# Layer 0's sample batches in another order on three engines

**Profiler page.** How to read it: one execution, slowest core, us unless ns; L and a number is a source line. 1 busy time by engine, 2 the same in 40 slices (tenths; PEclk the granted TensorE clock), 3 DMA queues, 4 the chain that set the end, 5 groups by cost and what they waited for, 6 DMA issues and landing times.

```text
span 1369.8 us, 18996 instructions
## 1 busy us (share of the span) xinstructions
PE 1193.8 (87%) x6635; PEld 602.1 (44%) x6636; DVE 475.4 (35%) x1035; ACT 337.6 (25%) x773; POOL 47.5 (3%) x81
## 2 busy tenths in 40 slices
PE   7998888887859999999589798898949999999856
PEld 3445666664433333333246445655433333333323
DVE  1012555552431111111444499366161111111263
ACT  1112444543011111211112414645011111211110
POOL 1200000000000000000100000000100000000100
PEclk9999999999959999999889999999958999999978
DMA  9935699979507799999541734334724979999721
GB/s 333 354 138 185 235 372 339 374 279 360 189 33 306 311 389 425 426 427 421 175 155 32 243 120 137 98 112 187 301 93 171 405 299 426 425 422 426 286 74 38
DMA packets 97278, 360.29 MB, mean 263 GB/s; under 512 B 17024, under 2 KB 35488, under 8 KB 75952
## 3 DMA queue, kind: packets, MB, share of 16 engines
q1 hardware_dynamic: 88528, 328.79, 61.6%
q0 software_dynamic: 5984, 21.59, 4.8%
q10 hardware_dynamic: 2688, 8.91, 1.7%
HBM read 341.48 MB, written 17.78 MB: 262 GB/s over the span
## 4 chain that ended last, share of the span: by engine, by line
PE 68%; DVE 10%; DMA 7%; SPq 5%; issue 5%; ACT 4%; DVEq 0%; POOL 0%; POOLq 0%; ACTq 0%
PE PS L871 15%; PE PS L597 13%; PE PS L892 7%; PE PS L844 6%; DMA ring<-in_moe_w_up 5%; PE PS L1019 4%; PE PS L1000 3%; PE PS L722 2%; PE PS L685 2%; PE PS L672 2%; SPq L360 2%; SPq L449 2%; PE PS L853 2%; PE PS L874 1%; PE PS L881 1%
## 5 line engine op out<-in xcount | busy, mean ns | idle before, releaser
L871 PE MATMUL PS<-ring,QKV 128*64 128x512 f32 (+1 forms) x512 | 231.2, 600 | 7.2 <-ACT QKV L1333 4.1
L874 PE MATMUL PS<-ring,QKV 128*64 128x512 f32 (+1 forms) x512 | 231.1, 600 | 0.0
L1333 ACT ACTIVATE QKV<-PS 128x512 f32<-128x512 f32 (+5 forms) x180 | 95.1, 528 | 399.2 <-PE PS L844 109.3
L597 PE MATMUL PS<-ring,XT 128*64 128x256 f32 (+1 forms) x576 | 150.6, 482 | 3.6 <-DMA ring<-in_a_w_in 2.9
L871 PEld LDWEIGHTS PS<-ring,QKV 128*64 128x64 f32 (+1 forms) x512 | 71.7, 142 | 153.1 <-issue 148.2
L892 PE MATMUL PS<-ring,QKV 128*64 128x512 f32 (+1 forms) x512 | 123.8, 598 | 0.0
L844 PE MATMUL PS<-X,QKV 128*64 128x512 f32 x432 | 103.6, 615 | 15.1 <-issue 15.1
L597 PEld LDWEIGHTS PS<-ring,XT 128*64 128x64 f32 (+1 forms) x576 | 71.1, 162 | 83.1 <-issue 73.0
L2004 DVE TENSOR_TENSOR QKV<-QKV,PS 64x512 f32<-64x512 f32 (+1 forms) x32 | 21.8, 680 | 233.8 <-ACT QKV L1508 233.8
L2009 DVE COPY QKV<-PS 64x512 f32<-64x512 f32 (+1 forms) x32 | 22.2, 693 | 189.1 <-PE PS L892 189.1
L1000 PE MATMUL PS<-ring,XT 128*128 128x512 f32 (+1 forms) x256 | 75.3, 509 | 7.7 <-ACT XT L1333 7.7
(11 more groups left out here) (311 smaller groups left out, 1304.5 us busy)
## 6 DMA issues: line engine op xcount, KB each, us to landing
ring<-in_moe_w_gate SPq DMA_DIRECT2D x32, 2048.0 KB, 12.1
ring<-in_moe_w_up SPq DMA_DIRECT2D x32, 2048.0 KB, 16.2
ring<-in_moe_w_down SPq DMA_DIRECT2D x32, 2048.0 KB, 14.1
ring<-in_cache_a_k SPq DMA_DIRECT2D x64, 512.0 KB, 6.0
ring<-in_cache_a_v SPq DMA_DIRECT2D x64, 512.0 KB, 5.7
ring<-in_a_w_in SPq DMA_DIRECT2D x5, 2048.0 KB, 25.5
ring<-in_ple_gate_w SPq DMA_DIRECT2D x4, 2048.0 KB, 13.2
ring<-in_cache_b_k SPq DMA_DIRECT2D x64, 128.0 KB, 2.0
```

The source lines that it names most:

```text
L597: ins = pe.matmul(PS[p0:p1, banks[u % 4], 0:c1 - c0], rows_of(k, t), wt[:, k, c0:c1], start=(k == 0), stop=(k == KD - 1))
L871: ins = pe.matmul(PS[0:m, 0, :], XE[:, k, 0:m], wg[:, k, :], start=(k == 0), stop=(k == KD - 1))
L874: ins = pe.matmul(PS[p1:p1 + m, 1, :], XE[:, k, 0:m], wu[:, k, :], start=(k == 0), stop=(k == KD - 1))
L1333: ins = act.activation(dst, src, ACT.Copy) if scale is None else \
```

**Timings so far.**

| what | value |
|---|---|
| median of 3 runs | 1376.06 us (1375.45 to 1377.22) |
| the profiled execution, its own time | 1371.64 us |
| its span in the trace | 1369.8 us |
| busy: PE, PEld, DVE, ACT | 87%, 44%, 35%, 25% |
| chain that ended last: PE, DVE, DMA | 68%, 10%, 7% |
| loop of the sample batches | about 128 to 322 us of the span |
| one page of keys or values of a sample | 512 KB, 6.0 or 5.7 us from issue to landing |

**Task.**

```python
def one(blk):
    bq, bpos = blk
    mask = k_pos[None, :] <= bpos[:, None]
    s = jnp.einsum('bqhcd,bkhcd->bhcqk', bq, k).astype(F32) * (HD_A ** -0.5)
    p = jax.nn.softmax(jnp.where(mask, s, -jnp.inf), axis=-1)
    a = p[:, :, 0] - lam * p[:, :, 1]
    return jnp.einsum('bhqk,bkhe->bqhe', a.astype(v.dtype), v)
```

**Patch.** The lists of TensorE, ScalarE and VectorE for one turn b are put in another order. On TensorE the query follows the second page turn; both prompt scores come ahead of the first past scores, and between and behind them the past values of b-1, now in two pieces (pages 0 to 4, then the rest); turns and values of the prompt are spread between page turns 4 to 7, and the second prompt values stand ahead of the second past scores. On ScalarE the exponential of b-1's scores precedes the query copy. On VectorE the row maximum is the last of the turn, behind the second prompt output.

```diff
 # TensorE
-            def past_values(b):
+            def past_values(b, first, last):
...
-                for j in range(NPAGE + 1):
+                for j in range(first, last):
...
-                ins.then_inc(S("pv_mm"), 1)
+                if last == NPAGE + 1:
+                    ins.then_inc(S("pv_mm"), 1)
...
                 page_turn(b, 0)
+                page_turn(b, 1)
                 query()
-                page_turn(b, 1)
                 page_turn(b, 2)
                 if b >= 1:
                     weights_turn(b - 1)
+                page_turn(b, 3)
                 scores0()
-                page_turn(b, 3)
+                if b >= 1:
+                    past_values(b - 1, 0, 5)
+                scores1()
+                if b >= 1:
+                    past_values(b - 1, 5, NPAGE + 1)
                 past_scores(b, 0)
-                if b >= 1:
-                    past_values(b - 1)
-                scores1()
                 page_turn(b, 4)
+                turn0()
                 page_turn(b, 5)
+                values0()
                 if b >= 1:
                     fold(b - 1)
-                turn0()
                 page_turn(b, 6)
-                values0()
+                turn1()
                 page_turn(b, 7)
-                turn1()
+                values1()
                 past_scores(b, 1)
                 new_scores_a(b)
-                values1()
 # ScalarE
                 copy_page(b, 0)
-                query()
                 copy_page(b, 1)
                 if b >= 1:
                     past_weights(b - 1)
+                query()
...
                 exponentials(0)
+                exponentials(1)
                 copy_page(b, 4)
+                turned(0)
                 copy_page(b, 5)
-                turned(0)
-                exponentials(1)
                 copy_page(b, 6)
+                turned(1)
                 copy_page(b, 7)
                 if b >= 1:
                     squares(b - 1)
                     prompt_squares(b - 1)
-                turned(1)
 # VectorE
-                copy_page(b, 0)
-                copy_page(b, 1)
-                copy_page(b, 2)
+                for j in range(4):
+                    copy_page(b, j)
                 scores(0)
-                copy_page(b, 3)
+                scores(1)
                 weights(0)
                 if b >= 1:
                     past_outputs(b - 1)
-                scores(1)
+                weights(1)
                 copy_page(b, 4)
                 copy_page(b, 5)
+                outputs(0)
                 if b >= 1:
                     folded(b - 1)
                 copy_page(b, 6)
-                weights(1)
-                outputs(0)
                 copy_page(b, 7)
+                outputs(1)
                 row_maximum(b)
-                outputs(1)
```

More of the change, by code:

```diff
@@ L761, in _ @@
             weights_turn(DB - 1)
-            past_values(DB - 1)
+            past_values(DB - 1, 0, NPAGE + 1)
             fold(DB - 1)
```

**Outcome.** Faster: a run takes 0.89% less time than it did.

The kernel went from 1376.06 us (median of 5, 1372.24 to 1377.7) to 1363.73 us (median of 5, 1359.49 to 1366.46): 0.9911 of the time before, 95% interval 0.9886 to 0.9936. The profiled execution of after took 1363.73 us, its span is 1361.9 us. Against the 1369.8 us of the trace before that is 7.9 us less; the medians lie 12.3 us apart, as the execution profiled before (1371.64 us) was one of its quick ones. In 15 more executions beside the experiments the kernel before had a median of 1373.27 us (1370.58 to 1378.12).

What follows compares the result with a forecast made beforehand. TensorE with its waits was taken to bound the sample batches: 2.4 us plus some gained, about 0.6 us put back, net about 1.9 us a batch; 13 us over seven batches plus perhaps 1 us gave 1362 us, range 1355 to 1369.

Steps and rivals of the forecast that it cites:

- three waits go and the one for the exponentials shrinks: TensorE, each sample batch: waits of 1.1, 0.5 and 0.8 us go, the 0.9 us wait shrinks; 2.4 us plus some.
- The 0.6 us that the prediction put back: Each batch: page 0's copy queues behind the row maximum, and last page copies still release the second past scores; about 0.6 us.
- Two of the reasons given for this: Two page turns and the fold cover the 1.1 us wait; one more page turn and the query shrink the 0.9 us.
- a turn would take 21.7 us, 1.9 us less: Sample batches of layer 0: net gain about 1.9 us a batch, from a period of 23.59 us to near 21.7 us.
- the bytes would barely fit, with a floor of 20.1 us by throughput: DMA in one batch: sixteen pages, 8.39 MB at 418 GB/s, take 20.1 us, so the period fits barely.
- The way to a slower kernel that it named: Next batch's keys asked for 5 us of work later; TensorE waits 2 us a batch beyond the gain; 1390 us; slower 0.06.
- The time, 1362 us: Whole kernel: forecast 1362 us, range 1355 to 1369; chance of faster by over 0.2% 0.89.
- 14 us for the loop: Sample batches of layer 0: 13 us over seven full batches, and perhaps 1 us from the first and last.

**Why the prediction came out right, and where it missed.**

**Main cause.** TensorE bounds the loop of the sample batches (one sample is one turn of it), and the new order takes four waits out of each turn, with the same work. Before, TensorE waited in each turn 1.1 us and 0.5 us for prompt outputs copied by VectorE, 0.9 us for the exponentials and 0.8 us for ScalarE's copy of a page; after, none of the four is left. Two of them were tried alone and are worth about their length: the past values put ahead of the first past scores, in the kernel before, took out the wait of 0.8 us and cut a turn from 23.59 us to 22.84 us; the second prompt values and their output put ahead of the new scores and the row maximum took out the wait of 0.5 us and cut it to 23.12 us. The waits of 1.1 us and 0.9 us were not taken out alone.

**Why it did not gain more.** With all four gone a turn could take 20.66 us, as the changed kernel does when the load queue asks for four key pages and then four value pages in place of one by one. As changed, it takes 22.53 us. Of the 2.93 us that the new order opens in a turn, 1.87 us go to a wait for key pages: 11.8 us in six turns, where the kernel before had none. The pages of the next sample are asked for when the first past scores have read the old ones, which now happens later in the turn, and page 3 is the seventh request in a queue of alternating keys and values. With the keys first the kernel took 1352.66 us against 1363.73 us, with the same bytes.

**Point by point.**

- That three waits go and the one for the exponentials shrinks was right in the trace; the last went too. The 0.6 us that the prediction put back, for a page copy behind the row maximum and for the last page copies of a turn, were too much: with the keys first TensorE waited 0.2 us a turn for the exponentials and 0.4 us in its own issue (0.2 us before), and for no page copy.
- Two of the reasons given for this are not what the diff does. Between the first prompt values and the second turn stand the fold and one page turn, not two, and one page turn stood there before; what moved is VectorE's copy of that output, which came behind the copy of page 6 and the second prompt weights, and now follows the copy of page 5. And the same three page turns and the query stand ahead of the exponentials' transposition before and after; what moved is the exponential, ahead of the query copy on ScalarE. That these two moves end the waits of 1.1 us and 0.9 us is read from the lists and the traces, not shown by a run.
- That a turn would take 21.7 us, 1.9 us less, is the step that missed. It took 22.53 us, 1.06 us less. Two terms were off, in opposite directions. What the order opens is 2.93 us a turn and not 1.9 us. And the sum put the wait for key pages at nothing, where it took 1.87 us back: it left out the way from the request of a page to its landing, with what stands ahead of it in the queue, 6.55 us from page 0 to page 3 in the requests and 7.31 us to the landing, in one turn of the trace.
- That the bytes would barely fit, with a floor of 20.1 us by throughput, looked at the wrong limit. With the value loads of six samples left out a turn took 20.67 us at 207 GB/s; with all of them and the keys first 20.66 us at 407 GB/s. Throughput set neither, though the second lies only 0.6 us above that floor. The Trainium skill, DMA: Bandwidth & Descriptors, section Queues, rings and completion order, says that each DMA engine consumes the descriptors of a ring in order. No run here shows that by itself, as the 6.55 us pass before page 3 is asked for at all: the requests leave the queue 1.09 us apart.
- The way to a slower kernel that it named, key pages asked for late so that TensorE waits, did come, with its mechanism and about half its size. It meant a wait 2 us longer than the gain, so close to 4 us a turn; the wait was 2.0 us and ate part of the gain.
- The time, 1362 us, was close to the 1363.73 us measured partly by luck. The sum had 14 us for the loop; the traces show 9.0 us up to the last turn (2.6 us in the first two turns, 6.4 us in the six behind them), and 7.9 us in all. The medians differ by 12.3 us, since the median before that the sum started from, 1376.06 us, lay above the execution that was profiled, 1371.64 us, and above a later median of the same kernel, 1373.27 us; against the later one the gain is 9.5 us. How much of the difference of the medians is spread between executions stays open.

**What to carry to other kernels.**

When waits of the bounding engine are filled, look at the next ring that closes: from the read that frees a buffer, through the queue of requests, to the landing and back to that read. Its length counts requests in the queue ahead of the one needed (here 1.09 us each), not only bytes. Where one queue serves loads needed soon and loads needed a turn later, ask for the first ones first: here that alone was worth 1.87 us a turn, with nothing else moved.

**What the runs showed of the hardware that was not expected.**

The tail of the loop did not gain what the turns did. In the kernel before, the last past values ran in 4.3 us, at a granted clock of 1.00 (the stretch from 317 to 321 us); in the kernel after, the same 72 matmuls took 5.6 us, part of them at 0.50, the lower of TensorE's two levels. The transposition of the exponentials ahead of them had waited 2.51 us before and 3.15 us after. With only the second prompt values and their output put ahead, in the kernel before, it waited 3.16 us: the prompt values, which had filled 0.6 us of this idle time behind the last scores, now run ahead of them. The rows of the kernel before, and a stretch with its granted clock (1.00):

```profile
314.03 1.20 PE L708 MATMUL PS<-C,PR 128*128 128x128 f32 x9 [2.51 <-ACT PR L1395]
316.10 3.66 PE L722 MATMUL PS<-ring,XT 128*32 128x256 f32 x64 [0.87 <-ACT XT L1333]
317.00:321.00 4.00, 3.34 (x61) 1.86 (x53) 0.48 (x1) 0.00 (x0) 0.00 (x0) 1.00 1.05 384
```

The same of the kernel after:

```profile
304.15 1.20 PE L708 MATMUL PS<-C,PR 128*128 128x128 f32 x9 [3.15 <-ACT PR L1398]
306.22 5.01 PE L722 MATMUL PS<-ring,XT 128*32 128x256 f32 x64 [0.87 <-ACT XT L1336]
```

A stretch of it, with its granted clock (0.50):

```profile
306.00:309.00 3.00, 2.78 (x28) 1.58 (x32) 0.00 (x0) 0.08 (x1) 0.00 (x0) 0.50 1.06 393
```

And of the kernel before with the past values ahead of the first past scores:

```profile
307.25 2.18 PE L708 MATMUL PS<-C,PR 128*128 128x128 f32 x9 [2.51 <-ACT PR L1395]
310.15 5.52 PE L722 MATMUL PS<-ring,XT 128*32 128x256 f32 x64 [0.72 <-ACT XT L1333]
```

This one had the same idle time of 2.51 us ahead of it as the kernel before, whose clock stayed up, and still ran in part at the lower level (0.50 from 308 to 311 us); its 72 matmuls took 6.1 us. So an idle time of the same length was followed by the lower clock in one of these two executions and not in the other; what decides it stays open. Here the lower clock is worth 1 to 2 us in the last past values, as much as the change gained in a whole turn.
